# One output-projection slab moved into the last attention step, and the convolution's mean and variance taken one step sooner

## The diff under test

`MEAN_STEP, VAR_STEP` go from 4, 6 to 3, 5. The first of the two slabs of the convolution's output projection is run by PE as the fill of step 7, ahead of that step's `turns` and `values`. ACT evacuates it at that place. DVE makes the lo part of the convolution's result (`split_lo(cv, 0, 4)`) ahead of the scaling of steps 4 and 5 and of the norm of the heads, where it stood behind them.

```diff
-        MEAN_STEP, VAR_STEP = 4, 6
+        MEAN_STEP, VAR_STEP = 3, 5
...
                     for _ in range(FILL[g]):
                         features(a_full)
+                    if g == len(STEPS) - 1:
+                        pe.wait_ge(xT_lo, n_lo.up())
+                        features(v_full, 4, 512)
...
                 attention([head_views(qT, kT), head_views(qB, kB)], [(v1, DIFF_V, 2), (vB, HD, 1)], fill,
                           rotated)
-                pe.wait_ge(xT_lo, n_lo.up())
-                for _ in range(2):
-                    features(v_full, 4, 512)
+                features(v_full, 4, 512)
                 turn_split(oc, KD)
...
                         nc.scalar.copy(xT[0][:, 0:4, :], cv).then_inc(xT_hi, 1)
+                    if g == len(STEPS) - 1:
+                        slab_evac()
 
                 attention(fill)
                 act.drain().then_inc(gates_ready, 1)
-                for _ in range(2):
-                    slab_evac()
+                slab_evac()
...
                         if g == 4:
                             head_scales(HEADS // 2, EPS2, 1.0 - lam_init)
+                        if g == 5:
+                            split_lo(cv, 0, 4)
                         if g == 6:
                             head_norm(0, HEADS // 2)
-                            split_lo(cv, 0, 4)
                         if half:
                             scaled(1, t, WIDTH)
```

## The computation

```python
y_a = conv_branch(u_conv, ...)     # 31-tap depthwise convolution, layer norm over 512 channels, silu, @ w_conv_out
y_b = diff_attention(dq, dk, dv, ...)
y_c = moba_attention(mq, mk, mv, ...)
gates = jax.nn.sigmoid(g + b_gate[l]).reshape(B, S, N_BRANCHES, D)
m = gates[:, :, 0] * y_a + gates[:, :, 1] * y_b + gates[:, :, 2] * y_c
x = layer_norm(DEEPNORM_ALPHA * x + m @ w_o[l], ln1_g[l], ln1_b[l])
```

## The kernel as it stood

| what | value |
|---|---|
| time, median of 3 runs | 1859.41 us (1858.84 to 1863.41) |
| the profiled execution, its time | 1858.74 us |
| its span | 1856.4 us |
| PE busy | 1637.5 us, 88% |
| PE weight loads busy | 1366.1 us, 74% |
| POOL busy | 794.4 us, 43% |
| DVE busy | 742.9 us, 40% |
| ACT busy | 681.1 us, 37% |
| mean granted TensorE clock | 0.941 of full speed |

### Its profile

How to read it: one execution, slowest core, us unless ns; L and a number is a source line. 1 busy time by engine, 2 the same in 40 slices (tenths; PEclk the granted TensorE clock), 3 DMA queues, 4 the chain that set the end, 5 groups by cost and what they waited for, 6 DMA issues and landing times.

```text
span 1856.4 us, 29128 instructions
## 1 busy us (share of the span) xinstructions
PE 1637.5 (88%) x11508; PEld 1366.1 (74%) x11508; DVE 742.9 (40%) x1567; ACT 681.1 (37%) x1173; POOL 794.4 (43%) x332
## 2 busy tenths in 40 slices
PE   5988899988887999869988887989799888879896
PEld 5868555448777555439978887988599788879884
DVE  5346211124455111145844345124458443451243
ACT  2443211113343111124366533544343655335442
POOL 2512000014121000018744565878578445658784
PEclk9988899998988999989999898999899998989998
DMA  7216799993226999975432343545345233435450
GB/s 240 91 68 276 296 420 420 421 420 113 85 88 276 407 421 420 421 291 178 163 106 100 114 177 134 193 149 199 136 162 179 94 112 107 171 144 186 156 181 23
DMA packets 55926, 386.87 MB, mean 208 GB/s; under 512 B 6256, under 2 KB 7664, under 8 KB 10480
## 3 DMA queue, kind: packets, MB, share of 16 engines
q1 hardware_dynamic: 55792, 385.01, 54.9%
HBM read 383.94 MB, written 1.05 MB: 207 GB/s over the span
## 4 chain that ended last, share of the span: by engine, by line
PE 64%; DVE 11%; PEld 8%; ACT 4%; issue 4%; DVEq 4%; DMA 2%; POOL 1%; ACTq 1%; PEldq 1%; SPq 0%
PE ps_a L858 10%; PE ps_a L501 7%; PE ps_a L502 7%; PE ps_a L503 7%; PE ps_o L882 6%; PE ps_v L501 4%; PE ps_v L502 4%; PE ps_v L503 4%; PEld ps_v L501 3%; PEld ps_v L503 3%; PEld ps_v L502 3%; PE ps_o L615 2%; DVE ps_o L1851 2%; PE ps_v L587 2%; DMA slabs<-in_w_gate 2%
## 5 line engine op out<-in xcount | busy, mean ns | idle before, releaser
L1995 POOL TENSOR_TENSOR w_lo<-slabs,w_hi 128x1024 fp32r<-128x1024 f32 x328 | 794.2, 2429 | 1038.8 <-ACT w_hi L1068 1037.5
L1068 ACT CAST w_hi<-slabs 128x1024 fp32r<-128x1024 f32 x328 | 341.0, 1045 | 379.7 <-PE ps_v L503 268.7
L501 PE MATMUL ps_a<-xT_hi,w_hi 128*128 128x256 f32 (+1 forms) x1360 | 392.0, 288 | 5.9 <-POOL w_lo L1995 5.9
L502 PE MATMUL ps_a<-xT_lo,w_hi 128*128 128x256 f32 (+1 forms) x1360 | 386.7, 284 | 0.0
L503 PE MATMUL ps_a<-xT_hi,w_lo 128*128 128x256 f32 (+1 forms) x1360 | 386.6, 284 | 0.0
L501 PE MATMUL ps_v<-w_hi,xT_hi 128*128 128x256 f32 (+2 forms) x768 | 252.4, 329 | 30.2 <-DVE xT_lo L1412 19.4
L501 PEld LDWEIGHTS ps_a<-xT_hi,w_hi 128*128 128x128 f32 (+1 forms) x1360 | 262.8, 193 | 10.1 <-POOL w_lo L1995 6.7
L502 PEld LDWEIGHTS ps_a<-xT_lo,w_hi 128*128 128x128 f32 (+1 forms) x1360 | 262.5, 193 | 1.5 <-issue 1.4
L503 PEld LDWEIGHTS ps_a<-xT_hi,w_lo 128*128 128x128 f32 (+1 forms) x1360 | 262.3, 193 | 0.0
L502 PE MATMUL ps_v<-w_lo,xT_hi 128*128 128x256 f32 (+2 forms) x768 | 250.4, 326 | 0.0
L503 PE MATMUL ps_v<-w_hi,xT_lo 128*128 128x256 f32 (+2 forms) x768 | 250.1, 326 | 0.0
(11 more groups left out here) (258 smaller groups left out, 2411.1 us busy)
## 6 DMA issues: line engine op xcount, KB each, us to landing
slabs<-in_weights SPq DMA_DIRECT2D x162, 1024.0 KB, 4.9
r<-in_w_gate SPq DMA_DIRECT2D x32, 1024.0 KB, 15.6
r<-in_w_up SPq DMA_DIRECT2D x32, 1024.0 KB, 16.7
slabs<-in_w_up SPq DMA_DIRECT2D x28, 1024.0 KB, 18.3
r<-in_w_down SPq DMA_DIRECT2D x28, 1024.0 KB, 18.3
slabs<-in_w_down SPq DMA_DIRECT2D x24, 1024.0 KB, 18.1
slabs<-in_w_gate SPq DMA_DIRECT2D x20, 1024.0 KB, 17.7
w_places<-in_w_gate SPq DMA_DIRECT2D x8, 1024.0 KB, 14.1
```

The costliest lines, as they stand in the source:

```text
L501: mm(o, w[0], y[0], start=start, stop=False, skip_group_check=True)
L502: mm(o, w[0], y[1], start=False, stop=False, skip_group_check=True)
L1068: nc.scalar.copy(w_hi[:, j % STAGES, 0:n].rearrange("p (k n) -> p k n", n=src.shape[2]), src).then_inc(hi_ready, 1)
L1995: nc.gpsimd.tensor_tensor(lo, src, hi.bitcast(F32), ALU.subtract).then_inc(lo_ready, 1)
```

## Timing with the edit

Run time stayed within half a per cent, up by 0.28%.

The changed kernel takes 1866.79 us (median of 7 runs, 1860.79 to 1868.99) where the kernel before took 1859.01 us (1858.05 to 1863.41) on the same chips. The ratio is 1.0028, 95% interval 1.0015 to 1.0042: slower by 2.8 to 7.8 us, 5.2 us by the ratio itself. The quotient of the two medians, 1.0042, is the upper end of that interval; all seven runs of the changed kernel were fast ones, so no slow state is behind the difference. The profiled execution took 1864.61 us, its span is 1862.3 us (1856.4 before), its mean granted clock 0.936 (0.941 before).

The account below looks back on a forecast made before the run. PE was taken to bound both stretches. About 3 us saved per layer, 6 us in both, less perhaps 1 us per layer for another clock fall, gave 4 us off: 1855.4 us, range 1850.5 to 1860.5 us.

Parts of the forecast that it names:

- The bound: In both changed stretches, at the end of a layer's attention, PE was said to be the bound.
- the gap at the silu: Near the end of a layer's attention PE idles 4.51 us; this stays, with PE starting near 1047.1 us, 0.8 us later.
- What runs at half clock: Behind the silu gap, projection work instead of transposes and value matmuls runs at half clock, which recovers in an estimated 4 us.
- The gain of the slab: At the end of attention, running the first projection slab earlier saves about 3 us per layer, 6 us in both.
- a second fall of the clock: The 4.6 us of transposes and values behind the moved slab may drop the clock again, perhaps 1 us per layer on average.
- the earlier mean and variance: They do not help at the silu, which ACT reaches behind the gates of step 6; no term in the sum.
- the likeliest case: For both layers' attention ends: 4 us off, to 1855.4 us, with no cost counted for the earlier mean and variance.
- the way to the other side: Clock no sooner back or falling again, start 0.8 us later, step 7's scores some 2 us late per layer: about 1865 us; slower 0.09.

## Afterwards

### Why the prediction was wrong

The forecast was 1855.4 us, in a range of 1850.5 to 1860.5 us, a gain over the kernel before. Measured were 1866.79 us, a loss.

**Main cause, as the runs show it.** The earlier variance step put the variance's block of twelve operations (inverse square root and normalisation) on DVE ahead of its work on the scores of step 7, and there it took 14.7 us. DVE came to those scores at 1033.6 us, 7.7 us after PE had begun to deliver them; ACT could not go on to its exponentials and weight parts, POOL had no `w_hi` to work on, and PE stood idle for 4.8 us in each layer and then ran at half clock. With only the mean and the variance one step sooner, and no slab moved, the kernel was 9.5 us slower than before (ratio 1.0051). With the whole change, but the inverse square root and the normalisation moved behind those scores, it was 14.1 us faster than before (0.9924), where the whole change was 5.2 us slower (1.0028).

**The bound and the gap at the silu: right behind that gap.** The prediction said that PE bounds the stretch, and that the idle time at the silu would stay and end at 1047.1 us, 5.3 us after PE's last work, since the moved slab needs the lo part. Measured gap: 5.20 us, in the changed kernel and in the one with the late square root alike. Ahead of it, in the fill of step 6, PE was no longer the bound in the changed kernel: DVE was.

**What runs at half clock: right in kind.** The prediction said that projection work brings the clock back sooner than transposes and value matmuls, and took 4 us. Behind the gap the clock was full again after about 2.9 us in the first layer and 5.8 us in the second, where with transposes and values first it had taken 11.1 us. The 32 value matmuls fell from 6.72 to 3.52 us.

**The gain of the slab: right for the stretch.** Forecast were 3 us per layer, 6 us in both, and 4 us after a deduction for a second fall of the clock. With the slab moved alone, the stretch from the last value matmuls ahead of the gap to the end of the phase was 2.9 and 2.8 us shorter. By the lengths of the attention phases the slab gave 6.0 us where the variance was early (282.8 against 276.8 us) and 3.6 us where it was late (274.2 against 270.7 us), where 2.2 us went to a lower clock in one layer ahead of the moved work; alone it made the kernel 2.8 us faster, with an interval from 0 to 5.6 us. The feared second fall behind the values did not come: in the first layer the clock stayed at 1.00 from 1057 us to the end of the phase.

**The step that failed: that the earlier mean and variance cost nothing in the likeliest case.** The prediction checked them only against the silu ("do not help", which is right: ACT is held by the gates of step 6 before it) and left them out of the sum. It named the delay of step 7's scores only in the way to the other side, as some 2 us per layer. Measured were 4.8 us of idle time per layer and a fill 7.3 us longer; in the lengths of the two phases the variance's earlier step cost 9.8 us. The page of before had the means to size it: its timeline showed the variance's 8.7 us standing behind the scores of step 7, and one of its operations taking 2.40 instead of 0.43 us beside a POOL operation. Ahead of the scores there was no room for it. Between the scores of step 6 and those of step 7 DVE had 8.2 us of idle time, beside 2.9 us of work on the heads' scales; the block alone took 8.7 us where it stood, and in its new place it met four POOL operations and took 14.7 us. The Trainium skill, "GPSIMD Engine Reference", section "1. Specifications", says that GpSimd's SBUF interfaces are shared with VectorE and that they contend when a DVE instruction has two SBUF inputs or runs in a two-port mode; the trace agrees, with 2.4 to 2.5 us for such operations next to 0.43 us for the same ones between POOL's.

**A term that was missing on the other side: the sums fill PE's own waits.** The mean's sum in step 3 stands in an idle stretch of PE, which shrank from 3.90 to 2.14 us. With the slab moved, putting the mean one step sooner made the two phases 3.6 us shorter, though about 3 us were lost again to a fall of the clock in step 5. The variance's sum in step 5 does the same to a gap of 2.2 us, of which 0.6 us is left in the changed kernel. The prediction spoke of neither.

**The size.** In the changed kernel the two phases are 2.6 us longer than before: -3.6 us for the slab, -3.6 us for the mean, and +9.8 us for the variance, each taken as the difference of two kernels that differ in that alone. The ratio says 5.2 us, with 2.8 to 7.8 us as its interval; what lies between 2.6 us and that is not traced to anything the change touches. In the other four kernels the phases of one profile and the ratio differ by 0.8 to 1.6 us.

### What to carry to other kernels

Before work is moved to an earlier step of a pipeline, look at the engine that carries it out, not only at the consumer that is to profit: list what stands behind it in that engine's order, and how much idle time there is ahead of the next thing others wait for. Split such work where its parts have different demands: here the short part, which frees a bank and lets PE fill an idle stretch, belongs early, and the long part belongs behind the scores; split so, the kernel was 14.1 us faster than before instead of 5.2 us slower. Size a block of DVE operations by the rows in which POOL is at work beside it, not by its quiet ones.

### What the runs showed of the hardware that was not expected

- A DVE operation on 128x256 fp32 values in SBUF took 0.42 to 0.43 us alone and about 2.45 us when it began while POOL's 128x1024 subtraction (2.3 to 2.5 us) ran; it ended some 0.3 us after POOL's. Three such in a block of twelve, where there had been one before, and a normalisation of 3.26 instead of 1.23 us, made the block 6 us longer. Where the DVE operation began first it kept its time: the normalisation of the kernel before began 0.17 us ahead of a POOL subtraction and took 1.23 us. Even a 128x8 operation with one tensor input took 2.25 us beside POOL, where it takes 0.17 us. Operations that read the scores from PSUM were not held: the mask and maximum on 128x256 values took 0.42 to 0.43 us in all 14 cases in which they began beside POOL in the kernel before. That POOL is the reason rests on these coincidences in time; POOL was not taken away in a run.
- In the changed kernel PE's clock came back at full 2.9 and 5.8 us after dense projection matmuls had resumed behind the gap, and 3.1 to 3.8 us after it in the three other kernels with the slab moved. It took 10.6 to 13.4 us where transposes and 128x64 value matmuls came first (the kernel before and the one with the two steps alone), although PE counts as busy in both. It is not so for every value matmul: in step 3 of the kernel before, four transposes, 16 value matmuls of 128x128 and eight score matmuls behind an idle stretch of 3.9 us were followed by the full clock 4.5 us after PE had resumed.
- An idle stretch of 4.8 us costs more than itself: the fill of step 6 grew from 11.9 us to 19.2 us, 7.3 us, since 24 of its matmuls ran at 0.21 instead of 0.12 us each.
